# A depthwise convolution's 31 taps, shared otherwise between TensorE and VectorE from block to block

**Profile.** How to read it: one execution, slowest core, us unless ns; L and a number is a source line. 1 busy time by engine, 2 the same in 40 slices (tenths; PEclk the granted TensorE clock), 3 DMA queues, 4 the chain that set the end, 5 groups by cost and what they waited for, 6 DMA issues and landing times.

```text
span 2351.7 us, 28977 instructions
## 1 busy us (share of the span) xinstructions
PE 2305.2 (98%) x10648; PEld 1846.0 (78%) x10648; DVE 1270.5 (54%) x1633; ACT 815.1 (35%) x1097; POOL 92.6 (4%) x79
## 2 busy tenths in 40 slices
PE   8999999999999999999999999999999999999997
PEld 7867788888875688888887777888887887888886
DVE  4355544444667754443547877554456665654553
ACT  4267432322423442232333554222223223322221
POOL 0000000000000000000003311000001001000002
PEclk9999999999999999999999999999999999999999
DMA  5211233332464133332332111333322322323331
GB/s 184 81 54 36 81 98 99 97 100 89 134 190 117 58 98 98 96 101 90 101 114 63 54 54 58 114 98 98 98 90 72 116 90 81 105 93 98 98 96 48
DMA packets 64041, 219.96 MB, mean 94 GB/s; under 512 B 8385, under 2 KB 8530, under 8 KB 63698
## 3 DMA queue, kind: packets, MB, share of 16 engines
q1 hardware_dynamic: 63954, 218.75, 29.3%
HBM read 208.44 MB, written 2.10 MB: 90 GB/s over the span
## 4 chain that ended last, share of the span: by engine, by line
PE 93%; DVE 3%; ACT 3%; issue 1%; DMA 0%; POOL 0%; SPq 0%; DVEq 0%; ACTq 0%; POOLq 0%
PE ps L1547 85%; PE ps L1923 1%; PE ps L1816 1%; PE ps L2042 1%; PE ps L2016 1%; PE ps L1678 1%; PE ps L1798 0%; ACT sl L505 0%; PE ps L1831 0%; ACT sl L503 0%; PE ps L2032 0%; PE ps L2021 0%; PE ps L1605 0%; DMA raw<-stream 0%; DVE m L840 0%
## 5 line engine op out<-in xcount | busy, mean ns | idle before, releaser
L1547 PE MATMUL ps<-xh,whi 128*128 128x512 f32 x1764 | 696.7, 395 | 1.8 <-DVE dv L1256 0.9
L1547 PE MATMUL ps<-xh,wlo 128*128 128x512 f32 x1764 | 687.0, 389 | 0.0
L1547 PE MATMUL ps<-xl,whi 128*128 128x512 f32 x1764 | 686.7, 389 | 0.0
L809 DVE TENSOR_TENSOR wlo<-raw,whi 128x1024 fp32r<-128x1024 f32 x380 | 473.7, 1247 | 252.1 <-ACT whi L357 243.4
L357 ACT ACTIVATE whi<-raw 128x1024 fp32r<-128x1024 f32 x380 | 398.7, 1051 | 508.9 <-PE ps L1547 507.9
L1547 PE MATMUL ps<-yh,whi 128*128 128x512 f32 x1116 | 436.3, 391 | 2.4 <-DVE yl L979 1.4
L1547 PE MATMUL ps<-yh,wlo 128*128 128x512 f32 x1116 | 434.4, 389 | 0.0
L1547 PE MATMUL ps<-yl,whi 128*128 128x512 f32 x1116 | 434.2, 389 | 0.0
L1547 PEld LDWEIGHTS ps<-xh,whi 128*128 128x128 f32 x1764 | 331.3, 188 | 80.4 <-issue 9.3
L1547 PEld LDWEIGHTS ps<-xl,whi 128*128 128x128 f32 x1764 | 331.3, 188 | 71.2 <-issue 3.8
L1547 PEld LDWEIGHTS ps<-xh,wlo 128*128 128x128 f32 x1764 | 331.1, 188 | 69.9
(11 more groups left out here) (239 smaller groups left out, 1837.1 us busy)
## 6 DMA issues: line engine op xcount, KB each, us to landing
raw<-stream SPq DMA_DIRECT2D x384, 512.0 KB, 3.5
u<-ub SPq DMA_DIRECT2D x120, 66.5 KB, 2.5
tapw<-taps SPq DMA_DIRECT2D x1, 3072.0 KB, 11.9
h<-x_t SPq DMA_DIRECT2D x8, 256.0 KB, 7.9
out_t<-h SPq DMA_DIRECT2D x8, 256.0 KB, 2.2
const<-consts SPq DMA_DIRECT2D x1, 1089.0 KB, 11.2
wgr<-w_glr SPq DMA_DIRECT2D x1, 512.0 KB, 8.0
vec<-vecs SPq DMA_DIRECT2D x1, 212.0 KB, 2.6
```

The costliest lines, as they stand in the source:

```text
L809: dve.tensor_tensor(wlo[:, a.slot], raw[:, a.slot], whi[:, a.slot].bitcast(F32), ALU.subtract)\
L1547: mm = pe.matmul(out, lhs, rhs, start=first and n == 0, stop=last and n == 2)
```

**Timings so far.**

| What | Value |
|---|---|
| device time, median of three runs | 2352.96 us (2352.52 to 2353.24) |
| time of the profiled execution / its span | 2353.5 us / 2351.7 us |
| TensorE matmul, busy | 2305.2 us (98%) |
| VectorE, busy | 1270.5 us (54%) |
| VectorE busy in 734 to 746 us / 746 to 758 us (12 us each) | 11.29 us / 9.09 us |
| TensorE busy, granted clock in 758 to 766 us (8 us) | 8.00 us, 1.00 |
| the same in 766 to 774 us (8 us) | 5.98 us, 0.90 |
| the same in 774 to 782 us (8 us) | 6.33 us, 0.89 |
| DMA of a shifted copy, issue to landing, min / median / max | 2.0 / 2.5 / 4.7 us |

**Reference program.**

```python
def conformer_conv(h, w_pw1, b_pw1, w_dw, b_dw, ln_g, ln_b, w_pw2, b_pw2):
    a = h @ w_pw1 + b_pw1
    u = a[..., :D_MODEL] * jax.nn.sigmoid(a[..., D_MODEL:])
    u = lax.conv_general_dilated(u, w_dw[:, None, :].astype(u.dtype), window_strides=(1,),
                                 padding=[(CONV_WIDTH - 1, 0)],
                                 dimension_numbers=('NWC', 'WIO', 'NWC'),
                                 feature_group_count=D_MODEL) + b_dw
    uf = u.astype(jnp.float32)
    mu = jnp.mean(uf, axis=-1, keepdims=True)
    var = jnp.mean(jnp.square(uf - mu), axis=-1, keepdims=True)
    u = ((uf - mu) * lax.rsqrt(var + EPS) * ln_g + ln_b).astype(h.dtype)
    return jax.nn.silu(u) @ w_pw2 + b_pw2
```

**Modification.** The number of four-tap groups on TensorE is no longer six for every block: it is 5 for blocks 0 to 5, 6 for block 6 and 7 for block 7. VectorE's own taps go from 7 in each block to 11, 11, 11, 11, 11, 11, 7 and 3. The waits count accordingly, VectorE takes four taps instead of three ahead of the gate's tile, and the tap weights and the shifted copies have room for seven groups.

```diff
-TAP_GROUPS = 6
+GROUPS = (5, 5, 5, 5, 5, 5, 6, 7)
+TAP_GROUPS = max(GROUPS)
 TAPS_PE = SHIFTS * TAP_GROUPS
-TAPS_OWN = TAPS - TAPS_PE
+OWN = tuple(TAPS - SHIFTS * g for g in GROUPS)
+OWN_AT = tuple(sum(OWN[:b]) for b in range(len(OWN) + 1))
...
-                for n in range(n0, n1):
-                    k, cvb = TAPS_PE + n, A["cv"][:, b]
+                for n in range(n0, min(n1, OWN[b])):
+                    k, cvb = TAPS - OWN[b] + n, A["cv"][:, b]
...
                 if b:
-                    own_taps(b - 1, 0, 3)
+                    own_taps(b - 1, 0, 4)
                 take_gate(b)
                 if b:
-                    own_taps(b - 1, 3, 4)
+                    own_taps(b - 1, 4, 5)
                 gated(b)
                 if b:
-                    own_taps(b - 1, 4, TAPS_OWN)
+                    own_taps(b - 1, 5, TAPS)
...
             join(5)
-            own_taps(7, 0, TAPS_OWN)
+            own_taps(7, 0, TAPS)
...
-                for m in range(TAP_GROUPS):
+                for m in range(GROUPS[b]):
                     for i in range(4):
                         mm = pe.matmul(ps[32 * i:32 * i + 32, 5 + b % 2], tapw[:, b, i, m],
                                        A["u4"][:, b % 3, i, SHIFTS * m:SHIFTS * m + T], start=m == 0,
-                                       stop=m == TAP_GROUPS - 1)
-                        if m == TAP_GROUPS - 1:
+                                       stop=m == GROUPS[b] - 1)
+                        if m == GROUPS[b] - 1:
                             mm.then_inc(s("cv_pe"), 1)
```

More of the change, by code:

```diff
@@ L1097, in gated @@
                     dve.wait_ge(s(f"u4_in{(b - 2) % 3}"), 16 * SHIFTS * 4 * ((b - 2) // 3 + 1))
-                    dve.wait_ge(s("cv_chain"), TAPS_OWN * (b - 1))
+                    dve.wait_ge(s("cv_chain"), OWN_AT[b - 1])
                 dve.scalar_tensor_tensor(A["ub"][:, b % 2, PAD:], ps[:, t.slot], col("b_pw1", b), A["t3"][:, b % 2],
@@ L1117, in own_taps @@
                     else:
-                        dve.wait_ge(s("cv_chain"), TAPS_OWN * b + n)
+                        dve.wait_ge(s("cv_chain"), OWN_AT[b] + n)
                         op = dve.scalar_tensor_tensor(cvb, u, tap, cvb, ALU.mult, ALU.add)
@@ L1122, in join @@
             def join(b):
-                dve.wait_ge(s("cv_chain"), TAPS_OWN * (b + 1))
+                dve.wait_ge(s("cv_chain"), OWN_AT[b + 1])
                 dve.wait_ge(s("cv_pe"), 4 * (b + 1))
```

**Outcome.** New time over old: 0.9979, so close to no change.

The changed kernel takes 2346.87 us against 2351.51 us for the kernel before (medians of 15 runs each): 0.9979 of the time, 95% interval 0.9972 to 0.9986, so 4.6 us are gained by the medians and 3.3 to 6.6 us by the interval. The three runs known at first had put the kernel before at 2352.96 us. One of the changed kernel's 15 runs took 3319.84 us at a mean granted clock of 0.65; it is left out of the ratio, and its cause is not known. The profiled execution after took 2346.87 us, its span is 2345.1 us.

What follows compares the result with a forecast made beforehand. TensorE was taken to bound the projection stage. The mean 5.5 us earlier at full clock, less about 1.6 us for a clock fall, gave 3.9 to 4.2 us gained: 2348.8 us, between 2346.9 and 2350.8 us.

Steps and rivals of the forecast that it cites:

- conv(5) starts 4.3 us earlier, by five groups of 0.87 us: Projection stage, TensorE: five tap groups removed before block 5's taps, which then start at 749.5 us, 4.3 us earlier.
- VectorE is 2.4 us late at the gate's tile of block 7: VectorE, block 7's gate: added taps and centering in blocks 5 and 6 make it 2.4 us late; `ub` about 1.9 us earlier.
- conv(7) waits 2.8 us for its shifted copies: TensorE ahead of block 7's taps: through conv(6) at 759.0 us, last copy lands at 761.8 us, a new 2.8 us wait.
- The clock falls inside conv(7) and costs 1.6 us: TensorE during block 7's taps: the new wait resembles the old 2.02 us one, so the granted clock falls, costing about 1.6 us.
- The sums follow conv(7) at once, and what follows the mean is unchanged: End of the stage: VectorE's three taps for block 7, 3.0 us fewer, no longer delay the sums; later work stays the same.
- 5.5 us at full clock: End of the stage: with the clock full the mean would start near 770.6 us, 5.5 us earlier.

**Why the prediction was close on the gain, in part by luck, and wrong in two of its steps.**

The main cause of the gain: TensorE has five groups of taps less to do ahead of the last three blocks, and VectorE's last taps no longer hold the sums over the channels. Neither part gives it alone. With only the early blocks changed the kernel took 2349.77 us, with only the last block 2349.45 us, with both 2346.87 us, against 2351.0 to 2351.5 us before. Counted from the start of the stage, with the granted clock at 1.00 up to the mean (with which VectorE begins the layer norm) in both kernels, the mean comes 4.72 us sooner. This adds up as follows, where conv(b) stands for the taps of block b on TensorE: the last three, conv(5) to conv(7), start 4.44 us earlier; against that stand a new wait of 1.59 us ahead of conv(7) and 0.20 us more in these three; the sums no longer wait 2.02 us; and they follow so closely on conv(7) that the records overlap by 0.05 us.

Point by point:

- **conv(5) starts 4.3 us earlier, by five groups of 0.87 us: right.** It is 4.44 us (749.28 - 642.51 against 753.82 - 642.61). The Trainium skill, TensorEngine Tiling (Array Packing), Key Properties, says that different tiles of the array can run matmuls in parallel; the trace agrees: a group of four 128x32 tiles costs 0.86 us, as much as one 128x512 matmul of the sums.
- **VectorE is 2.4 us late at the gate's tile of block 7: right.** It takes the gate at 751.83 us, and TensorE had gone on to conv(5) at 749.28 us, 0.10 us before a VectorE without lag would start: 2.45 us.
- **conv(7) waits 2.8 us for its shifted copies: too long, this term was mis-sized.** It waited 1.59 us. The last copy was issued at 758.41 instead of 759.3 us and landed 2.02 instead of 2.5 us later. The forecast had taken the median landing of all copies, while the eight DMA copies of block 7 landed after 2.0 us in the median in the kernel before too. It had also kept the row of issues as long as before, 5.1 us from `ub` to the last issue; it was 4.4 us. In the trace of the kernel before one of these eight issues took 1.33 us, in the changed kernel none more than 0.59 us; what made that one long was not tried.
- **The clock falls inside conv(7) and costs 1.6 us: this step failed.** In both profiles of the changed kernel the granted clock was 1.00 through conv(7), so the term was 0 there. Such a fall does exist: with 12 of block 7's 16 copies by DMA the wait was 4.12 us, the clock fell to 0.50 and conv(7) took 7.58 instead of 6.21 us. The forecast had read one fall after one wait of 2.02 us as what such a wait does. The same kernel in a second execution had the same wait and no fall.
- **The sums follow conv(7) at once, and what follows the mean is unchanged: right but for the clock.** From the mean to the first result of the second projection it took 25.9 us where the clock fell there and 24.3 us where it did not.
- **2348.8 us, 4.2 us gained: the gain was close, the level was not.** The medians are 4.6 us apart, and 2346.87 us lies just below the stated range of 2346.9 to 2350.8 us. Most of the miss is the base: 2352.96 us came from three runs, and fifteen gave 2351.51 us, 1.45 us lower. The profile at hand was one of the longer executions too, with two falls of the clock worth 1.7 and 1.6 us.

That the gain came close was in part luck. The forecast counted from a profile with a fall at the sums, so 1.70 us of its 5.5 us at full clock come from being rid of that fall; the second execution of the same kernel did not have it. It then took off 1.6 us for a fall in conv(7) that did not come. The two nearly cancel and leave 3.9 us; for the 0.3 us from there to 4.2 us the forecast gives no term. Without either fall its own sum gives 3.8 us at the mean, against the 4.72 us measured, and the wait ahead of conv(7), taken 1.2 us too long, is more than this difference of 0.9 us; smaller terms go the other way.

**What to carry to other kernels.**

When two engines share a divisible job, compare their finish at the end of the stage and not their busy time: here the early blocks should lean on the engine with slack, and the last block on the one that has time left there. At the mean the early blocks alone gave 2.8 us and the last block alone 1.2 us, both together 4.7 us, each compared at the same clock up to the mean. After moving work, follow the later engine's lag to the next thing it feeds (here a DMA and a matmul group). When the effect looked for is a few microseconds, take a second profile of the same kernel before charging a wait with a fall of the clock, and compare stages from a common mark.

**What the hardware showed that was not expected.**

TensorE's clock after short waits differed between two profiles of one kernel. After the sums' wait of 2.02 us it fell in one profile of the kernel before and not in the other; after the wait of 2.0 to 2.1 us at the second projection it fell in four of eight profiles; after 1.59 to 1.61 us ahead of conv(7) it did not fall in three; after 2.71 and 4.12 us it fell, each seen once. Where a fall lay on the path it cost 1.4 to 1.7 us, between 2.4 and 1.2 GHz. In the three profiles where the clock had just fallen at the sums or in conv(7), it fell again at the second projection once, in the kernel before. The Trainium skill, TensorE: Matmul & The Clock Gate, What's actually happening, says that the throttled clock is the default, that activity releases it, and that the window in which activity is judged runs freely and does not start anew with the kernel. The two profiles of the kernel before, 159.37 and 156.06 us for the same work, fit that; no run here moved a wait against that window, so it stays open whether that alone decides.
